# Attention pairs in a two-block hybrid kernel: the order of score products, exponentials and turned weights

## The diff under test

It reorders the attention stage; no computation is added or dropped.

- PE: from pair 1 on, `qk(t + 1)` and `qk(t + 2)` of a pair stand next to each other behind the first three row tiles; `turn_p(t - 2)` follows at once, then three row tiles, `turn_p(t - 1)` and the last two.
- ACT: for c = 0 and c = 2 `exps(t)` stands ahead of `turned_p(t - 3)`, and the tanh moves behind both. `high` and `queries_high` move to the head of the pair. `exps(t)` gets a wait for the transposes `turn_p(t - 3)`, which read the tile that it overwrites.
- DVE: `gate(p)` moves from substep 2 of its pair to behind the first `maxes` of the next pair.

```diff
-                for t in range(1, 24):
-                    p, c = t // 3, t % 3
+                for p in range(1, 8):
+                    t = 3 * p
                     qk(t)
-                    elif c:
-                        rows(4 + p, (0, 2, 5)[c], (0, 4, 7)[c])
-                    if c == 0 and p > 1:
+                    if p > 1:
                         a_pv(p - 2)
-                    if t >= 3:
-                        turn_p(t - 3)
-                    if t > 1:
-                        rows(4 + p, (0, 4, 7)[c], (2, 5, 8)[c])
+                    turn_p(t - 3)
+                    rows(4 + p, 0, 3)
+                    qk(t + 1)
+                    qk(t + 2)
+                    turn_p(t - 2)
+                    rows(4 + p, 3, 6)
+                    turn_p(t - 1)
+                    rows(4 + p, 6, 8)
...
                     act.wait_ge(m_ready, L * 24 + (t + 1))
+                    if t > 2:
+                        act.wait_ge(t_done, L * 48 + (t - 3) * 2 + 2)
...
-                    if t >= 3:
-                        turned_p(t - 3)
...
-                    if t % 3 == 2 and t < 24:
-                        act.wait_ge(slab_done, G * 4 + (4 + p + 1) + PRIMED)
-                        act.activation(TH, gem[:, 3, :], A.Tanh, scale=0.5).then_inc(th_ready, 1)
-                    if t < 24:
+                    if t < 3:
                         exps(t)
-                    if t in (5, 8, 11, 14):
-                        queries_high(p + 3)
-                    if t % 3 == 1 and t < 24:
+                        if c == 1:
+                            high(G, 7)
+                        else:
+                            tanh(0)
+                    elif t > 23:
+                        turned_p(t - 3)
+                    elif c == 0:
                         high(G, 4 + p + 3)
+                        if p in (2, 3, 4, 5):
+                            queries_high(p + 2)
+                        exps(t)
+                        turned_p(t - 3)
+                    elif c == 1:
+                        turned_p(t - 3)
+                        exps(t)
+                    else:
+                        exps(t)
+                        turned_p(t - 3)
+                        tanh(p)
...
                     maxes(t)
+                    if c == 0:
+                        gate(p - 1)
                     normalise(t - 1)
-                    if c == 2:
-                        gate(p)
...
+                gate(7)
                 normalise(23)
```

More of the change, by code:

```diff
@@ L698, in layer @@
                         qk(0)
-                for t in range(1, 24):
-                    p, c = t // 3, t % 3
-                    qk(t)
[L702 to L705, removed]
-                    elif c:
-                        rows(4 + p, (0, 2, 5)[c], (0, 4, 7)[c])
-                    if c == 0 and p > 1:
-                        a_pv(p - 2)
-                    if t >= 3:
-                        turn_p(t - 3)
-                    if t > 1:
-                        rows(4 + p, (0, 4, 7)[c], (2, 5, 8)[c])
+                qk(1)
+                rows(4, 0, 1)
+                a_norm(9)
+                rows(4, 1, 5)
+                qk(2)
+                rows(4, 5, 8)
+                for p in range(1, 8):
+                    t = 3 * p
+                    qk(t)
+                    if p > 1:
+                        a_pv(p - 2)
+                    turn_p(t - 3)
[6 more added lines that the diff above has]
+                    rows(4 + p, 6, 8)
                 a_pv(6)
@@ L1281, in layer, with tanh @@
                     a_square(k + 6)
+                def tanh(p):
+                    act.wait_ge(slab_done, G * 4 + (4 + p + 1) + PRIMED)
+                    act.activation(TH, gem[:, 3, :], A.Tanh, scale=0.5).then_inc(th_ready, 1)
                 for t in range(1, 27):
-                    p = t // 3
-                    if t >= 3:
-                        turned_p(t - 3)
+                    p, c = t // 3, t % 3
                     if t == 1:
```

## The program it belongs to

```python
s = jnp.einsum('bnqhgd,bnjhd->bhgnqj', qb, kwin) * (HEAD_DIM ** -0.5)
s = jnp.where(valid, s, -1e30)
m = jnp.maximum(jnp.max(s, axis=-1, keepdims=True), sink_l)
p = jnp.exp(s - m)
p = p / (jnp.sum(p, axis=-1, keepdims=True) + jnp.exp(sink_l - m))
o = jnp.einsum('bhgnqj,bnjhd->bnqhgd', p, vwin)
return o * jax.nn.silu(gate)
```

## Baseline

| what | value |
|---|---|
| runs | 2994.95, 2993.08 and 2993.25 us; median 2993.25 us |
| the profiled execution | time 2995.79 us, span of its instructions 2994.0 us, granted TensorE clock 0.997 |
| PE busy | 2962.3 us, 99% of the span |
| PE weight loads busy | 2435.9 us, 81% |
| DVE, POOL, ACT busy | 1746.1 us (58%), 1412.7 us (47%), 1192.3 us (40%) |
| chain that ended last | PE 86%, issue 7%, POOL 5%, ACT 1%, DVE 1% |

### Profiler output for the unedited kernel

One profiled execution on the slowest core, in us unless ns is written; L12 is line 12 of the kernel. 1 busy time (PEld: TensorE's weight loads), 2 busy tenths in 40 slices (PEclk: granted clock), 3 DMA queues, 4 the chain that ended last, 5 costly groups with the idle time before them and its releaser, 6 DMA issues.

```text
span 2994.0 us, 41937 instructions
## 1 busy us (share of the span) xinstructions
PE 2962.3 (99%) x14220; PEld 2435.9 (81%) x14220; DVE 1746.1 (58%) x2633; ACT 1192.3 (40%) x1819; POOL 1412.7 (47%) x1040
## 2 busy tenths in 40 slices
PE   8999999999999999999999999999999999999998
PEld 6888888878888888888887888878888888788886
DVE  7986677874524598568687543367763344611214
ACT  4233333484333424333347533246554323422223
POOL 5443443455545443444355545534344544554544
PEclk9999999999999999999999999999999999999999
DMA  4222222212223322222221223222222323233222
GB/s 152 95 75 71 97 77 85 85 43 99 92 99 107 120 97 79 84 89 73 79 91 51 91 93 99 97 85 72 76 77 85 113 85 104 86 98 99 95 96 91
DMA packets 73273, 267.91 MB, mean 89 GB/s; under 512 B 8128, under 2 KB 9024, under 8 KB 72768
## 3 DMA queue, kind: packets, MB, share of 16 engines
q1 hardware_dynamic: 70560, 254.84, 25.6%
q10 hardware_dynamic: 2592, 11.46, 1.1%
HBM read 262.07 MB, written 4.19 MB: 89 GB/s over the span
## 4 chain that ended last, share of the span: by engine, by line
PE 86%; issue 7%; POOL 5%; ACT 1%; DVE 1%; DVEq 0%; ACTq 0%; POOLq 0%
PE gem L386 19%; PE gem L388 19%; PE gem L387 19%; POOL wlo L319 5%; PE gem L800 2%; PE gem L802 2%; PE gem L801 2%; PE gem L508 2%; PE gem L509 2%; PE gem L507 2%; PE gem L627 2%; PE gem L629 1%; PE gem L628 1%; PE gem L653 1%; PE xp L671 1%
## 5 line engine op out<-in xcount | busy, mean ns | idle before, releaser
L319 POOL TENSOR_TENSOR wlo<-raw,whi 128x512 fp32r<-128x512 f32 x956 | 1317.9, 1400 | 1548.6 <-ACT whi L962 1548.5
L962 ACT ACTIVATE whi<-raw 128x1024 fp32r<-128x1024 f32 x478 | 504.3, 1056 | 671.1 <-PE gem L388 514.5
L386 PE MATMUL gem<-zhi,whi 128*128 128x512 f32 x1664 | 649.5, 390 | 0.3 <-DVE zlo L1609 0.3
L388 PE MATMUL gem<-zhi,wlo 128*128 128x512 f32 x1664 | 647.6, 389 | 0.0
L387 PE MATMUL gem<-zlo,whi 128*128 128x512 f32 x1664 | 647.4, 389 | 0.0
L386 PE MATMUL gem<-hhi,whi 128*128 128x512 f32 x1280 | 498.7, 390 | 0.0
L388 PE MATMUL gem<-hhi,wlo 128*128 128x512 f32 x1280 | 498.0, 389 | 0.0
L387 PE MATMUL gem<-hlo,whi 128*128 128x512 f32 x1280 | 498.0, 389 | 0.0
L386 PEld LDWEIGHTS gem<-zhi,whi 128*128 128x128 f32 x1664 | 312.4, 188 | 65.5 <-DVE zlo L1609 0.8
L388 PEld LDWEIGHTS gem<-zhi,wlo 128*128 128x128 f32 x1664 | 312.4, 188 | 65.4
L387 PEld LDWEIGHTS gem<-zlo,whi 128*128 128x128 f32 x1664 | 312.4, 188 | 64.7 <-issue 0.2
(11 more groups left out here) (439 smaller groups left out, 4346.0 us busy)
## 6 DMA issues: line engine op xcount, KB each, us to landing
raw<-in_slabs SPq DMA_DIRECT2D x478, 512.0 KB, 3.4
U<-in_x SPq DMA_DIRECT2D x4, 512.0 KB, 7.2
U<-in_x ACTq DMA_DIRECT2D x1, 2048.0 KB, 10.0
xsave<-U ACTq DMA_DIRECT2D x1, 2048.0 KB, 6.5
U<-xsave ACTq DMA_DIRECT2D x1, 2048.0 KB, 9.9
out_y<-yr SPq DMA_DIRECT2D x8, 256.0 KB, 2.2
tab<-in_tab_ret ACTq DMA_DIRECT2D x2, 512.0 KB, 7.9
tab<-in_tab_att ACTq DMA_DIRECT2D x2, 512.0 KB, 3.6
```

The lines of the kernel that those rows point to most:

```text
L319: part = pool.tensor_tensor(wlo[:, k % 4, c], raw[:, k % 2, c], whi[:, k % 4, c].bitcast(f32), O.subtract)
L386: pe.matmul(o, wh, hi, start=(n == 0), stop=False)
L388: mm = pe.matmul(o, wl, hi, start=False, stop=(n == len(terms) - 1))
L962: act.activation(whi[:, k % 4, :], raw[:, k % 2, :], A.Copy).then_inc(hi_done, 1)
```

## On the chip

Change in run time: +0.91%.

The changed kernel takes 3021.71 us, median of 3021.22, 3021.71 and 3021.79; the kernel before 2993.59, median of four runs (the three of the table above and 2993.93). The medians differ by 28.1 us: the changed kernel is slower. The ratio is 1.0091, with a 95% interval of 1.0078 to 1.0105. A fourth run of the changed kernel took 5010.56 us at a granted clock of 0.556 and is left out. The two profiled executions took 3021.22 and 2995.79 us, 25.4 apart.

The account below looks back on a forecast made before the run. The attention stage was taken as bound by what PE streams. Added waits of 2.33 + 7.92 + 1.69 = 11.94 us per layer, twice 23.9, plus 9 for the clock, put 2993.25 at 3026 us; range 3005 to 3045.

Parts of the forecast that it names:

- The path through DVE and ACT: Attention pair from its first row tile: `a_pv` starts 11.35 us later with `turn_step`, 10.57 without, as the copy waits behind exponentials.
- The gate in pair 1: PE's row tiles in pair 1 wait for DVE's gate, now behind the next pair's first maxima: 2.33 us per layer.
- The stalls at `a_pv`: PE waits for ACT's copy at `a_pv`: 2.08 us in a pair with `turn_step`, 1.30 in one without.
- The saved edges: Score blocks side by side on PE save 0.50 us per pair, 7.0 us in all if nothing waits.
- The clock: PE may return at half clock after stalls: 0 to 48 us, taken as 9 us, a fall at half of 12 stalls.
- The sum: Both layers' attention stalls, 23.9 us, and 9 for slower clock: 32.9 us on the median, 3026 us.
- only the gate waits: Rival: copies reach `a_pv` in time and only DVE's gate delays PE; 3.7 us in all, 2997 us; chance 0.09.
- The edges alone: Rival: attention stage meets no new wait, so PE's saving of 7.0 us shows in full, 2986 us; chance 0.04.

Follow-up runs that it names:

- three, three and two: The best kernel with row tiles three, three and two instead of four, two and two: 2995.64 us, 1.0005.
- The best kernel: Changed kernel with row tiles four, two and two, exponentials before the copy only in substep 0, gate in its old place, `head_split` later: 2989.52 us, 0.9985.
- both waits undone: Changed kernel with the copy ahead of exponentials in substep 2, and tanh and gate of pair 0 in their old places: 2999.15 us, 1.0014.

## Review

### Why the prediction was right, and where it was off

**The path through DVE and ACT** was right, to a few hundredths, in the pairs behind the first. In the pair with R = 638.60, against the prediction's times behind R: first score block 2.27 (2.26), waiting DVE 3.26 (3.25), its `normalise` 4.70 (4.70), second maxima 7.10 (7.10), exponentials 8.66 (8.62), `a_pv` 11.34 (11.35). The next R is 14.52 later (14.54), and 13.67 without `turn_step` (13.76). The run with `turn_step` moved takes 0.85 off those pairs alone (14.52 to 13.67). That the copy cannot pass the exponentials in front of it is seen on ACT from 645.66, where it stands idle, to 648.94, though its data are there from 646.07. The Trainium skill, TensorE: Matmul & The Clock Gate, Architectural detail, states that ScalarE's queue is strictly first in, first out; these rows agree. The run with the copy first shows the price: 20.7 us by the medians, 18.9 by the profiled stages.

In pair 1 of layer 1 the path was 0.66 us longer, 12.01 (1610.38 to 1622.39) at a granted clock of 1.00, which the prediction did not have. DVE shows a step that is 0.80 us longer:

```profile
1615.04 0.95 DVE L2096 TENSOR_TENSOR sm<-sm 128x4 f32<-128x4 f32 x1
```

This first step of `normalise` takes 0.15 us in the pair at 638.60. Here it ends at 1615.99, and POOL's `low` ends at 1615.98 (1613.44 and 2.54). With `turn_step` moved, in layer 0, the same step takes 0.91 us and ends at 613.55, `low` at 613.54. The two end together; what holds the step was not tried.

**The gate in pair 1** was right: 2.32 and 2.24 us, against 2.33.

**The stalls at `a_pv`** were put in the right place, but sized some 0.5 us too large: 1.5 to 1.65 and 0.73 us, against 2.08 and 1.30. Three were longer: 1.82 where the clock had fallen before, and 2.62 and 1.95 at the first and the last `a_pv` wait of layer 1. PE's pair without waits is 12.50 (12.46 predicted). The difference is not gained: PE loses it earlier, at the second score block, which starts 0.88 us behind the first, 0.25 more than with nothing to wait for (0.63), with a slow entry of its own. The prediction saw that wait and said that the slack at `a_pv` hides it; it does, since `a_pv` starts when the copy is done either way. Its other half, that without the cover it is paid in each pair, is what the run with three, three and two shows, at 12.86 to 12.50.

**The saved edges** were there, 0.46 us per pair against 0.50, and two blocks side by side take 1.26 us as forecast (about 1.2). The best kernel has the gain, and the changed kernel has lost it in its waits. The Trainium skill, TensorEngine Tiling (Array Packing), Key Properties, states that a change of tiling mode drains TensorE; the 0.46 us per pair agrees with it, though no run here tells this from another cost at the edge of a score block.

**The clock** is the term that was mis-sized: 9 us, as six falls of 1.5. There were two in the stage. In layer 1 the pair behind the fall takes 16.07 (1622.39 to 1638.46) instead of 14.53, so 1.54. In layer 0 the stretch from 608.19 to the `a_pv` at 620.90 lasts 12.71, which is 1.36 more than the path's 11.35, but only 0.70 more than the 12.01 of the same stretch in layer 1, where the clock stayed at 1.00. So the two falls cost 2.2 to 2.9 us. A wait of 1.52 us at the program's start was taken as the measure for waits of about that length here. None of the waits of 1.5 to 1.65 us at `a_pv` brought a fall, nor did the wait at that same place of the program in the changed kernel's profiled execution (last section).

**The sum** then closes. In layer 0 the stretch from the row tile that has 0.16 us of waiting ahead of it (at 597.27 before, at 596.37 after) to `a_pv(6)` (693.38, 705.53) grew from 96.11 to 109.16, by 13.05 us. In layer 1 (from 1586.81 to 1682.92 before, from 1598.64 to 1708.81 after) it grew from 96.11 to 110.17, by 14.06. Together that is 27.1 us, where the prediction had 23.9 and 9 for the clock: the clock took 2.2 to 2.9, and layer 1 alone holds 1.0 us of longer steps that the path did not have (0.66 in pair 1, 0.36 in the pair ahead of its last `a_pv` wait). With 2.9 and 1.0 taken off, 23.2 us are left for the 23.9. The forecast of 3026 us is 4 above the measured time: the clock was put 6 to 7 too high, and the steps that were put at nothing made up 1.0 of that by luck. The profiled executions differ by 25.4 us, less than the stages. Of that, 1.2 us is a fall of the clock at the program's start, which the kernel before had in its profiled execution and the changed one had not: from the first row behind that wait to the stage, PE took 579.81 us (17.46 to 597.27) and 578.59 (17.78 to 596.37).

**The rival "only the gate waits"** was sized too low. The run with the copy first is that case made by hand: its two pairs per layer with a late gate take 13.40 to 13.62 us where 13.2 was forecast for three, the clock falls in pair 1, the other pairs keep 12.87 to 12.89, and the total is 3001 in place of 2997. "The edges alone" needed more than a shorter path: ACT's order, the gate and a fourth row tile together, and the first pair of each layer never came free of its wait.

### What to carry to other kernels

When work is moved on an engine that executes in order, ask of every instruction that ends up behind a waiting one who needs its result and when: here a copy of 0.85 us with ready data stood behind 1.6 us of idleness and 1.7 us of exponentials, and it set the time of a stage in which PE had next to no wait. Write the path to the next repetition from the durations in the trace of before, engine by engine; it came out to a few hundredths in most pairs before the changed kernel had run, and it named the step of DVE that could be moved off it. Here a gain of 0.5 us per repetition on PE was only to be had with that much slack on the other engines: a wait taken away moves PE up to the next one, so the arrangement has to be mended as a whole.

### What the runs showed of the hardware that was not expected

The same wait did not always bring down the clock. The wait of 2.32 us in pair 1 of layer 0 came with a fall in the changed kernel and in the one with the copy first, but not with `turn_step` moved. Stretches of that kernel behind the wait that ends at 607.94 (columns as in the earlier trace rows):

```profile
608.00:610.00 2.00, 2.00 (x9) 1.52 (x9) 0.69 (x2) 2.00 (x9) 1.80 (x2) 1.00 0.06 23
610.00:612.00 2.00, 2.00 (x19) 1.55 (x18) 0.81 (x3) 0.87 (x2) 2.00 (x2) 1.00 0.00 0
```

The kernel with both waits undone fell behind a wait of only 1.67 us in the same pair, where `a_pv` in the changed kernel waited 1.56 to 1.65 us without one:

```profile
611.00:613.00 2.00, 1.80 (x11) 1.59 (x12) 1.77 (x6) 1.17 (x4) 2.00 (x3) 0.72 0.00 0
613.00:615.00 2.00, 2.00 (x8) 1.61 (x7) 1.90 (x4) 1.85 (x5) 1.11 (x1) 0.50 0.00 0
```

Elsewhere it is the other way round: with PE's new order alone the clock fell behind a wait of 1.55 us in layer 1, while in the changed kernel it stayed at 1.00 behind the gate's wait of 2.24 us in that layer.

The clearest case is the program's start, which is the same in both kernels. The wait of 1.52 us that the prediction took as its measure is there in the changed kernel too, at 1.51 us, and this time the clock stayed up:

```profile
17.78 0.50 PE L467 MATMUL gem<-zhi,whi 128*128 128x512 f32 x1 [1.51 <-DVE zlo L1726]
...
18.00:21.00 3.00, 2.83 (x12) 2.01 (x12) 2.91 (x4) 1.56 (x3) 0.86 (x1) 1.00 0.26 67
```

So the length of a wait by itself did not tell here whether 1.2 GHz would follow. What does was not tried apart from the rest and stays open. Executions of one kernel differ too: with the copy first, ten ran from 2998.39 to 3004.03 us, at mean granted clocks of 0.998 to 0.996. The two falls of the changed kernel's stage cost 2.2 to 2.9 us together.
